# Padding the rows of an intermediate DRAM tensor, so that the transfers into it have smaller packets

**Profiler page.** The page is one execution under the profiler, slowest core; times in us unless marked ns, Lnnn a source line. Parts: engine busy times, 40 slices in busy tenths (PEclk is TensorE's granted clock), DMA queues, the critical chain, the costliest instruction groups (busy, mean ns, idle before and its releaser), DMA issues.

```text
span 1475.6 us, 34982 instructions; the slowest of 8 cores (1454.5 to 1475.6 us)
## 1 busy us (share of the span) xinstructions
PE 1282.6 (87%) x11792; PEld 975.3 (66%) x11792; DVE 603.8 (41%) x1267; ACT 858.5 (58%) x1846; POOL 232.9 (16%) x253
## 2 busy tenths in 40 slices
PE   3537777267989998999999999999999999999977
PEld 1435565155857776786878677867776777757756
DVE  3414246152573455446434624352434434242122
ACT  3337564253556567566756775667576766766512
POOL 2112211032003102200310031003100130003103
PEclk9968898598999999999999999999999999999999
DMA  7997989965635563563455344524443243417795
GB/s 199 157 77 118 117 113 114 158 164 177 219 115 178 193 185 120 175 203 117 148 175 175 102 149 159 177 87 149 144 149 126 91 136 128 129 64 246 198 279 208
DMA packets 96410, 225.69 MB, mean 153 GB/s; under 512 B 40560, under 2 KB 47344, under 8 KB 95728
## 3 DMA queue, kind: packets, MB, share of 16 engines
q1 hardware_dynamic: 73904, 199.16, 42.8%
q0 software_dynamic: 22336, 24.30, 14.8%
HBM read 235.99 MB, written 28.52 MB: 179 GB/s over the span
## 4 chain that ended last, share of the span: by engine, by line
PE 73%; DMA 11%; ACT 5%; issue 5%; DVE 4%; another core or an unknown queue 2%; SPq 1%; POOL 0%; ACTq 0%; DVEq 0%; POOLq 0%
PE bank L759 15%; PE bank L778 15%; PE bank L660 7%; PE bank L678 7%; PE bank L661 7%; PE bankM L516 4%; PE bankM L585 4%; DMA wr<-wff_bf 3%; DMA V<-cckv 3%; DMA x_in<-xp_all 2%; PE bankM L529 2%; PE bankM L583 2%; DMA stg_in<-w_in 2%; PE bankM L497 1%
## 5 line engine op out<-in xcount | busy, mean ns | idle before, releaser
L1004 ACT ACTIVATE PT<-bank 128x512 bf16<-128x512 f32 x576 | 334.8, 596 | 139.4 <-PE bank L661 103.1
L1491 POOL TENSOR_TENSOR hid<-rl 128x512 bf16<-128x512 f32 (+1 forms) x144 | 151.1, 1051 | 753.2 <-ACT rl L1043 544.1
L759 PE MATMUL bank<-xn2T,wr 128*128 128x256 bf16 x2048 | 247.6, 275 | 23.9 <-DMA wr<-wff_bf 13.0
L778 PE MATMUL bank<-wr,hid 128*128 128x256 bf16 x2072 | 253.9, 275 | 10.3 <-DMA wr<-wff_bf 8.1
L678 PEld LDWEIGHTS bank<-V,PT 128*128 128x128 bf16 x2176 | 166.4, 98 | 124.0 <-issue 7.9
L660 PE MATMUL bank<-qlatT,KT 128*128 128x512 bf16 x544 | 207.0, 381 | 42.0 <-ACT PT L1006 32.1
L759 PEld LDWEIGHTS bank<-xn2T,wr 128*128 128x128 bf16 x2048 | 196.0, 98 | 53.7 <-issue 29.7
L778 PEld LDWEIGHTS bank<-wr,hid 128*128 128x128 bf16 x2072 | 198.7, 99 | 37.0 <-issue 12.9
L678 PE MATMUL bank<-V,PT 128*128 128x129 bf16 x2176 | 210.7, 220 | 3.1 <-ACT PT L1004 2.9
L661 PE MATMUL bank<-qrT,krT 128*128 128x512 bf16 x544 | 206.9, 380 | 0.0
L1043 ACT ACTIVATE rl<-bank 128x512 f32<-128x512 f32 x128 | 76.5, 598 | 129.3 <-PE bank L759 129.0
(11 more groups left out here) (188 smaller groups left out, 1787.3 us busy)
## 6 DMA issues: line engine op xcount, KB each, us to landing
wr<-wff_bf SPq DMA_DIRECT2D x259, 512.0 KB, 4.0
x_in<-xp_all SPq DMA_DIRECT2D x33, 512.0 KB, 4.4
wff_bf<-w_ffn POOLq DMA_DIRECT2D x16, 1024.0 KB, 16.3
wt<-wff_bf SPq DMA_DIRECT2D x29, 512.0 KB, 8.2
x<-xp_all SPq DMA_DIRECT2D x16, 512.0 KB, 4.9
y_own<-ff_sb SPq DMA_DIRECT2D x16, 512.0 KB, 3.1
stg_in<-w_in SPq DMA_DIRECT2D x8, 720.0 KB, 6.2
V<-cckv POOLq DMA_DIRECT2D x16, 256.0 KB, 7.0
```

Source lines behind the costliest of these rows:

```text
L759: ins = pe.matmul(out[:, f2 * n:(f2 + 1) * n], w[:, ch, f2 * 128:(f2 + 1) * 128], t.xn2T[:, ch, 0:n], start=ch == 0, stop=ch == 7)
L778: ins = pe.matmul(out[:, tt * 256:(tt + 1) * 256], t.hid[:, fc, tt * 128:(tt + 1) * 128], w[:, fc % 8, :], start=fc == 0 and tt == 0, stop ...
L1004: act.activation(t.PT[u % 3][:, 0:n], src, AF.Exp, scale=ATTN_SCALE).then_inc(s["s_P"], 1)
L1491: pool.tensor_tensor(t.hid[:, 2 * i:2 * i + 2, 0:n], r, r, ALU.mult).then_inc(s["s_hid"], 1)
```

**Old kernel.**

| | before |
|---|---|
| time, median of 3 | 1476.65 us |
| time of the profiled execution | 1477.11 us |
| its span, slowest core (3) | 1475.6 us |
| spans of the eight cores | 1454.5 to 1475.6 us |
| PE busy | 1282.6 us, 87% |
| ACT / DVE / POOL busy | 858.5 / 603.8 / 232.9 us |
| DMA, share of 16 engines: SyncE's queue / GpSimd's queue | 42.8% / 14.8% |
| the chain that ended last: PE / DMA | 73% / 11% |

**Task.**

```
x = x + rms_norm(mix, g_post_mix)                       # token mixers: RG-LRU and MLA attention
hid = relu(einsum('btd,df->btf', rms_norm(x, g_pre_mlp), w_up))   # w_up   1024 x 4096, f32
ff  = einsum('btf,fd->btd', square(hid), w_down)                  # w_down 4096 x 1024, f32
x = x + rms_norm(ff, g_post_mlp)
```

**Patch.** The bf16 tensor in DRAM gets rows of 2112 elements, of which the first 2048 are used. The output of a cast is then no longer one contiguous stretch, and it is split at its rows, into packets of 4096 bytes of bf16 in place of 32768. The data, the 16 casts, their places in the plan, and the loads that read the slabs back (already row by row, 4096 bytes for each of 128 partitions) have the same sizes as before.

```diff
@@ declare
     t.tab = din("tab", [NX + 1, 128, 32])
-    t.wff_bf = nc.dram_tensor("wff_bf", [32, 128, 2048], BF16, kind="Internal").ap()
+    t.wff_bf = nc.dram_tensor("wff_bf", [32, 128, 2112], BF16, kind="Internal").ap()[:, :, 0:2048]
     t.y_own = dout("y_own", [NOWN * 128, D]).rearrange("(b p) d -> b p d", p=128)
```

**Effect.** The edit saved 0.6% of the run time.

| | before | after |
|---|---|---|
| time, median of 16 runs each, on the same chip | 1478.01 us | 1468.86 us |
| ratio, 95% interval | | 0.994 (0.9922 to 0.9957) |
| time of the profiled execution | 1477.11 us | 1471.6 us |
| its span, slowest core | 1475.6 us (core 3) | 1470.1 us (core 7) |

Executions in which one die was disturbed (1500 us and more) are in the medians and not in the ratio. The change wins 0.6%, about 9 us, where 38 were forecast.

The account below looks back on a forecast made before the run. TensorE bounds the span, but DMA bounds about 206 to 290 us. Terms -61 + 11 + 15 = -35 us, and about 2 us more from the clock, gave 1439 us, range 1418 to 1460 us.

Parts of the forecast that it names:

- the 50 us to be won at x_in: At the x_in load and the wait behind it, about 50 of 36.17 + 24.78 = 61 us go with shorter packets.
- the 15 us to be given back to the feed-forward: Feed-forward starting near 245 us while casts run: slabs wanted every 3 us come every 6, taking back some 15 us.
- Where the time was lost before the change: From about 206 to 290 us, an x_in load waits for 8 cast packets of 4.5 us each, 36 us.
- the forecast price of 0.76 us: Turn at the x_in load after the change: 0.56 us cast packet plus 0.2 us own packet, 8 turns about 6 us.
- the forecast 6: While casts run, turns with them allow the feed-forward one slab in about 6 us.
- its 35 us: Sum over the x_in waits and the feed-forward start: -61 + 11 + 15 = -35 us, before the clock.
- The clock gives 2 us: TensorE's granted clock falls less, worth about 2 us more gain.
- A high fixed cost of a 4096-byte packet: DRAM-to-DRAM casts take twice as long, V loads and slabs wait longer, near 1500 us; chance of slower 0.04.

**Why the prediction was wrong.**

Main cause of the measured outcome: eight casts of feed-forward weights, queued between 202 and 229 us, keep the DMA engines busy until the last of them lands, with large packets at 280 us and with small ones at 287 us (means of the cores), and almost all of what TensorE no longer waits for x_in, the activations of the next blocks, it then waits for the first slab of feed-forward weights. Mean over the cores, 32.3 us were won ahead of the first slab load and 30.1 us lost behind it. With seven eighths of the eight down casts taken out (six of them in that queue, two later), the changed kernel took 1432.56 us and the kernel before, with its large packets, 1434.03 us. From the x_in loads to the end the mean core took 1211.3 and 1212.4 us, against 1244.1 and 1249.3 us with whole casts: 33 to 37 us belong to the casts, and 5 us to the size of their packets.

Two terms of the forecast's sum failed, with about the same weight: the 50 us to be won at x_in were 32.3, and the 15 us to be given back to the feed-forward were 30.1.

- *Where the time was lost before the change: right, by turns between the queues.* A load of x_in with 8 packets for each engine was to wait for 8 cast packets of about 4.5 us, and 36.17 us stand in the chain of waits; the 24.78 us behind it are the second load of the pair, which landed at 286.82 us. The exact 36 is partly luck: by the packets' starts on the slowest core, the load's first packet began 8.1 us after the issue, and then the 8 for each engine went by in six turns of about 5 us, one or two of them behind each cast packet. The Trainium skill, "DMA: Bandwidth & Descriptors", section "Queues, rings and completion order", states that each DMA engine takes turns between queues packet by packet, with 9 to 17 descriptors typical for a packet. The trace agrees on the turns and not on that size: one or two rows of 4096 bytes went in a turn. After the change the turn has about the forecast price of 0.76 us: the second load of the pair landed 6.7 us behind the first, 0.84 us for each of 8 packets.
- *About 50 of 61 us won there: this failed, it was 32.3 us.* The waits of 61 us in the chain had covered other work of the stage, which now shows. With the down casts all but gone the pair of loads landed in 12.0 us in place of 20.6, and the same stage still took 35.7 us, against 34.9 after the change and 67.2 before. So some 32 us were all that stood there.
- *Casts take back some 15 us from the feed-forward: this failed too, it was 30.1 us.* The forecast let slabs take turns with casts, one in 6 us, and counted only the slabs. But here the loads and stores of SyncE's queue landed in the order of their issue, and a packet of 128 bytes paid for a turn like one of 4096: between 237.6 and 277.8 us, 40 small packets and 8 large ones for each engine went by, about 0.84 us each. By the landings on the slowest core, 8 small ones took 4.7 to 5.8 us and the 8 large ones 6.5 us. With the small packets out, the slab came 16 us sooner over the cores, at 7 us a slab behind it, close to the forecast 6. Even so some 28 us were given back, 14 ahead of the first step of the feed-forward and 14 in its first 8 steps, and the total hardly moved (1241.2 in place of 1244.1 us from the x_in loads to the end). The fault lies deeper than the small packets. In 200 to 300 us the engines were already busy for 0.88 of the time before the change, which leaves 12 us to be filled by a better order; the measured gain, 5 to 9 us, is inside that. The forecast named the conserved engine time, but never held its 35 us against the idle share. That this share is a firm bound is argued and not shown: with casts in packets of 2048 bytes the mean core took 1235.1 us from the x_in loads to the end, 14.2 us less than before the change, on another chip.
- *The clock gives 2 us: about nothing.* In 200 to 300 us the granted clock was 0.78 in place of 0.76 on the slowest cores, and TensorE was busy for 56.0 us in place of 53.6 on the mean core: it idles nearly as long, only later.
- *Not forecast: 6.0 us* from the 8th to the 16th step of the first feed-forward pass. Its slabs meet the last two casts, and on the slowest cores the small stores beside them landed sooner (the last one 5.4 us after its issue in place of 11.6). This is more than the whole net gain of the mean core, 5.2 us from the x_in loads on. Why this stage gained is not shown by a run of its own; with these two casts cut as well it took 28.2 us in place of 34.9.
- *A high fixed cost of a 4096-byte packet: did not come.* Mean over all casts and cores, such a packet took 0.53 us and one of 32768 bytes 3.95 us, 0.49 us for each 4096; a packet of 2048 bytes took 0.27 us (with the cache loads, which have that size too, in the mean). That is 8% more for each byte from large to small, while other traffic runs between them.

The direction was right, though a gain of 0.6% in place of 2.6% is a fourth of what was forecast. The size was wrong, because a wait that ends with a shared queue was priced as if its removal let the rest run nearly freely.

**What to carry to other kernels.**

Before forecasting a gain from fairer or finer packets, read the DMA share of the stretch: what is idle there is a first estimate of what order can win (12 us here, 5 to 9 measured), and the rest may only move to the next consumer. Then list everything in the queue ahead of that next consumer, by packets and not by bytes, small stores above all. What pays in such a stretch is fewer bytes or other work behind which they can hide: here 33 to 37 us for the down casts, at either packet size.

**What the runs showed of the hardware that was not expected.**

- A small packet costs a turn. In after, a store of 64 KB in 128 packets took 16.7 us to land (median of two), and a load of 512 KB, in 128 packets too, 18.4 us (median of four). Without casts in the way the same store landed in 2.0 us (changed kernel with the down casts cut).
- Packets that mix with another queue's are on record as longer. Over the whole span, for the same bytes, SyncE's queue went from 42.8% of the engines' time to 46.0% and the casts' queue from 14.8% to 16.1%:

```profile
q1 hardware_dynamic: 73904, 199.16, 46.0%
q0 software_dynamic: 25920, 24.30, 16.1%
```

  A share summed from packets is thus no measure of work left; bytes moved in a stretch (13.73 MB before, 14.22 MB after, 14.33 MB with few small packets, 15.08 MB with 2048-byte packets, each for 200 to 300 us) say it better, though each of these cores is at another point of the plan. Counted from 15 us ahead of the x_in pair to 85 us behind it, as means of the cores, they are 13.7, 14.3, 14.7 and 15.4 MB.
- The order of a cast's dimensions alone took the kernel from 1458.0 to 1641.17 us at the same packet size of 2048 bytes: with two steps outermost the DMA share was 0.46 in 120 to 200 us of the slowest core, with 128 rows outermost 0.91.
